# A two-layer hybrid trunk with experts: the order of the GLU, the left halves of the last products, and one more home for expert weights in each layer

## The chip, the core and the metric

The kernel runs on one core of a Trainium2 chip. The metric is the device time of one execution in microseconds; of the kernel before, the median of three runs is 741.11 us (740.82 to 744.07). All times in the profile are counted from the first instruction of one profiled execution.

## The reference

The input is x of 1 x 256 x 1024, float32. Two layers are applied, each of them a mixer and a mixture of experts, both added to the residual stream h, and a last RMS norm follows:

```python
for layer in range(2):
    hn = rmsnorm(h, norm_mix[layer])
    h = h + (mixer_ab if layer == 0 else mixer_cd)(hn, ...)
    h = h + hier_moe(rmsnorm(h, norm_ffn[layer]), ...)
return rmsnorm(h, norm_final)
```

`mixer_ab` is a matrix-memory LSTM with 4 heads beside a gated short convolution. `mixer_cd` is an S5 state space model beside HGRN2 with 4 heads. Its parts that matter here: z = gelu(S5 output), y_s5 = z * sigmoid(z @ w_glu + b_glu); o = head_rmsnorm(HGRN output) * silu(og), where og is the last 512 columns of the input projection; and [y_s5, o] @ w_out is the mixer's output. `hier_moe` computes 32 experts of 1024 x 256 (gate, up) and 256 x 1024 (down); each token takes the two best experts of its best group.

## The kernel before

Every engine has its own program, and semaphores order them. The 256 tokens are two blocks (b) of 128 rows. H holds the residual stream.

**Weights.** SyncE issues all large loads, in one fixed order: 14 half units of layer 0's input projection, 4 output units, 96 expert matrices, then layer 1's 10 half units (u, f, q, i, g, two each), the GLU matrix, 4 output units and again 96 expert matrices. Each is 1 MiB, 8 KB on each of 128 partitions. They go into a ring of 12 slots, taken in turn; a load waits until the slot's last user has signalled `done`. One slot is lent to the mixer of layer 1 for a while. Some expert matrices have a home outside the ring (`spare`, line 239): the units m = 8, 9, 10, 14, 16, 17 and 18 of layer 0, and the same and m = 6 of layer 1, in tables and arena parts that have served their purpose by then. `free_spare` (line 419) says what SyncE waits for before such a load. Such a home is used once in a layer. Raw S5 weights (b and c, with runs of 64 and 256 bytes) are loaded during layer 0's input projection (line 511), into the table ET.

**Experts.** They are worked through in 8 quads of 4. A quad takes 12 matrices: gate m = 12i to 12i+3, then up, then down. TensorE gathers the tokens of a quad (L1589), multiplies by gate and up (L1605), transposes, multiplies by down (L1637), in two halves of 512 columns, and combines the result into four PSUM banks, (block, half) each, which collect over all quads (L1650). ScalarE copies each half of the down result to Y (L631, L633). In the last quad the four down matrices are loaded as left halves and then right halves. TensorE does the left products when the left halves have landed and the right products when the right ones have; after both it combines: left half for both blocks, right half for both blocks. VectorE then adds the banks to H (`add_experts`, L1222), ScalarE squares a block of H over all 1024 columns with a running sum and takes the root (`norm`, L606 and L607), VectorE scales. Eight small products of ones (`keep_warm`) stand in the last quad before some waits for weights.

Between the quads of layer 0 the S5 tables are prepared (`preparation`): quad 1 waits for the raw S5 weights on VectorE, quad 5 builds masks.

**Output products.** The projections of a mixer's output are done in parts: ScalarE rounds a half unit of weights to its high part (`split_hi`, L686), VectorE subtracts for the low part (`split_lo`, L885), and the mix is split the same way (`mix_hi`, `mix_part`). TensorE does three products for each pair (L1544), 24 for a unit. Three buffers hold the high parts. In the last unit block 0 is finished first, then block 1: for each k both halves n. `add_out` (L904) adds two banks for each block.

**Layer 1's mixer** on TensorE: half units of the input projection, each in two parts, and between them the S5 steps and the eight levels of HGRN (L1883). After the last half unit come HGRN's output products (L1930 to L1933) into banks 2 and 3, GLU (L1921) into banks 0 and 1, the transposes of the head outputs (L1555) and the four output units. On ScalarE: the copy of the last half unit (og), Silu over it (L784), three splits, the copies of HGRN's output, the root of the head norm, four sigmoids (L797), the split of the mix. VectorE: gate weight (L893), squares of the heads, the head scale and product (L877, L880), the product with the sigmoids (L1471), splits.

## Time and profile before

| | us |
|---|---|
| median of 3 runs | 741.11 (740.82 to 744.07) |
| the profiled execution | 744.37 |
| its span, first to last instruction | 742.60 |
| TensorE busy in products | 625.6 (84%) |
| VectorE / ScalarE / GpSimd busy | 297.1 / 162.0 / 96.3 |
| mean granted TensorE clock | 0.939 |
| moved from and to HBM | 240.95 MB |

The chain of work that ended last, followed back from the last instruction, is TensorE for 47% of the span, DMA for 28% and VectorE for 14%. A wait in the profile names the work that ended it last. PE is TensorE, DVE VectorE, ACT ScalarE, SP SyncE; PEclk is the granted clock as a share of full speed. A busy share of the DMA is a mean over 16 engines, and a load has landed when the slowest of them is done with its part.

### The profile page before, as it was taken

What the parts mean: (1) busy time and instruction counts of PE and PEld (TensorE: products, weight loads), DVE (VectorE), ACT (ScalarE), POOL (GpSimd) and SP (SyncE); (2) the same over time, 40 slices, a digit from 0 to 9 for tenths busy, and PEclk for the clock granted to TensorE, in tenths of its full rate; (3) what the DMA queues carried; (4) which work ended last, traced back from release to release, by engine and by line L of the source; (5) the groups of instructions that cost most, each with busy time, mean ns of one, the idle gap of its engine ahead of it and who ended that gap; (6) DMA issues with size and microseconds to landing.
All of it is one profiled execution on the core that took longest, in us unless ns stands there. A gap on an engine that the chain in (4) does not pass through costs nothing.

```text
span 742.6 us, 13410 instructions
## 1 busy us (share of the span) xinstructions
PE 625.6 (84%) x5905; PEld 453.8 (61%) x5905; DVE 297.1 (40%) x698; ACT 162.0 (22%) x225; POOL 96.3 (13%) x65
## 2 busy tenths in 40 slices
PE   8999979999969587589699999889999676875974
PEld 6999977865525344346488787768755343442541
DVE  3802396671334254510319778646711110110102
ACT  4545344302200000030211134633100000000002
POOL 4786600000000000600000335000000000000000
PEclk9999999999998898899999999979999988979898
DMA  9989748769999999999992233755899999999992
GB/s 276 317 252 285 295 134 319 291 255 423 421 419 421 421 420 422 419 421 394 346 366 79 111 114 116 283 177 214 326 410 372 424 421 420 421 421 421 421 402 109
DMA packets 71383, 240.95 MB, mean 324 GB/s; under 512 B 15612, under 2 KB 40216, under 8 KB 47768
## 3 DMA queue, kind: packets, MB, share of 16 engines
q1 hardware_dynamic: 70168, 237.92, 82.7%
q10 hardware_dynamic: 1152, 2.11, 0.8%
q8 instruction: 50, 0.82, 0.4%
q14 instruction: 13, 0.11, 0.0%
HBM read 238.96 MB, written 1.05 MB: 323 GB/s over the span
## 4 chain that ended last, share of the span: by engine, by line
PE 47%; DMA 28%; DVE 14%; SPq 5%; ACT 2%; issue 2%; POOL 0%; POOLq 0%; DVEq 0%; ACTq 0%
DMA ring<-in_moe_w_up_dram 25%; PE pair L1605 10%; PE pair L1754 8%; PE pair L1516 5%; PE pair L1544 5%; PE pair L1637 3%; DMA ring<-in_moe_w_down_dram 3%; PE pair L1589 3%; SPq L460 2%; SPq L465 2%; PE bank L1544 2%; PE pair L1650 2%; PE pair L1519 1%; SPq L462 1%; PE pair L1838 1%
## 5 line engine op out<-in xcount | busy, mean ns | idle before, releaser
L1605 PE MATMUL pair<-ring,arena 128*32 128x256 f32 x1904 | 136.4, 432 | 67.6 <-DMA ring<-in_moe_w_up_dram 47.6
L1605 PEld LDWEIGHTS pair<-ring,arena 128*32 128x32 f32 x1904 | 77.4, 124 | 124.7 <-issue 96.6
L1189 DVE TENSOR_TENSOR arena<-arena,pair 128x256 f32<-128x256 f32 x16 | 6.7, 421 | 239.0 <-PE pair L1605 238.9
L1637 PE MATMUL pair<-ring,arena 128*32 128x512 f32 x464 | 58.6, 595 | 12.1 <-DMA ring<-in_moe_w_down_dram 4.3
L1589 PEld LDWEIGHTS pair<-arena,XN 128*128 128x128 f32 x512 | 58.4, 192 | 6.9 <-issue 5.8
L1589 PE MATMUL pair<-arena,XN 128*128 128x128 f32 x512 | 61.4, 278 | 1.0 <-DVE arena L1163 1.0
L1754 PE MATMUL pair<-hi_parts 128*128 128x256 f32 x208 | 60.1, 289 | 2.1 <-DVE arena L1320 2.1
L560 POOL TENSOR_TENSOR ring_lo<-ring,hi_parts 128x1024 fp32r<-128x1024 f32 x23 | 57.1, 2493 | 28.1 <-ACT hi_parts L686 27.8
L631 ACT ACTIVATE arena<-pair 128x512 f32<-128x512 f32 x16 | 9.6, 597 | 232.4 <-PE pair L1637 232.4
L686 ACT ACTIVATE hi_parts<-ring 128x1024 fp32r<-128x1024 f32 x42 | 43.8, 1054 | 41.0 <-PE pair L1754 19.4
L1754 PEld LDWEIGHTS pair<-hi_parts 128*128 128x128 f32 x208 | 40.6, 195 | 2.7 <-DVE arena L1320 2.3
L1754 PE MATMUL pair<-hi_parts,ring_lo 128*128 128x256 f32 x144 | 41.5, 288 | 0.0
L1754 PE MATMUL pair<-XT_lo,hi_parts 128*128 128x256 f32 x144 | 41.4, 288 | 0.0
L1637 PEld LDWEIGHTS pair<-ring,arena 128*32 128x32 f32 x464 | 16.9, 109 | 38.5 <-issue 27.0
L1516 PE MATMUL pair<-XT,ring 128*128 128x256 f32 x160 | 37.8, 394 | 0.0
L1181 DVE TENSOR_TENSOR arena<-pair,NW 128x512 f32<-128x512 f32 x32 | 21.9, 690 | 33.6 <-PE pair L1589 33.6
L1650 PE MATMUL pair<-arena 128*128 128x512 f32 x64 | 34.4, 618 | 0.0
L629 ACT ACTIVATE arena<-pair 128x256 f32<-128x256 f32 x16 | 6.1, 383 | 128.7 <-PE pair L1605 128.7
L1516 PEld LDWEIGHTS pair<-XT,ring 128*128 128x128 f32 x160 | 30.9, 197 | 5.2 <-issue 0.6
L1650 PE MATMUL bank<-arena 128*128 128x512 f32 x64 | 32.7, 592 | 0.0
L563 POOL TENSOR_TENSOR COS<-iota,s 128x2048 f32<-128x2048 f32 x1 | 3.6, 3608 | 213.3 <-DVE chmask L1150 213.3
L1544 PE MATMUL pair<-hi_parts,mix_parts 128*128 128x512 f32 x80 | 28.1, 417 | 2.9 <-DVE ring_lo L885 2.9
(439 smaller groups left out, 1021.3 us busy)
## 6 DMA issues: line engine op xcount, KB each, us to landing
ring<-in_moe_w_gate_dram SPq DMA_DIRECT2D x62, 1024.0 KB, 18.0
ring<-in_moe_w_up_dram SPq DMA_DIRECT2D x57, 1024.0 KB, 18.1
ring<-in_moe_w_down_dram SPq DMA_DIRECT2D x50, 1024.0 KB, 19.0
ring<-in_ab_w_in_dram SPq DMA_DIRECT2D x14, 1024.0 KB, 11.7
ring<-in_cd_w_in_dram SPq DMA_DIRECT2D x10, 1024.0 KB, 12.1
ring<-in_moe_w_down_dram SPq DMA_DIRECT2D x16, 512.0 KB, 14.8
ring<-in_ab_w_out_dram SPq DMA_DIRECT2D x4, 1024.0 KB, 9.5
arena<-in_moe_w_down_dram SPq DMA_DIRECT2D x4, 1024.0 KB, 6.9
```

The costliest lines, as they stand in the source:

```text
L460: sp.dma_start(columns(to, 0), columns(src(k, i * QE + r), 0)).then_inc(left_in, 16)
L465: sp.dma_start(columns(to, 1), columns(src(2, (NQ - 1) * QE + r), 1)).then_inc(landed, 16)
L560: pool.tensor_tensor(w_lo, w, w_hi.bitcast(F32), ALU.subtract).then_inc(lo_ready, 1)
L686: sc.activation(w_hi, w, ACT.Copy).then_inc(hi_ready, 1)
L1181: v.tensor_tensor(XG[:, 4 * g:4 * g + 4, :], bank[g][:, :].rearrange("p (c t) -> p c t", t=P), NW[:, 2 * layer + 1, 4 * g:4 * g + 4].unsqu ...
L1516: ins = mm(ps[g], w[:, c, g * P:(g + 1) * P], XT[:, c, :], start=c == 0, stop=c == KC - 1)
L1544: ins = mm(bank[first + 2 * bb + n][:, :], m, w[:, cut_n], start=start and k == 0 and j == 0, stop=stop and k == 1 and j == 2)
L1589: ins = mm(bank[c // 4][:, (c % 4) * P:(c % 4 + 1) * P], xc[:, b, c, :], S[:, b], start=b == 0, stop=b == NB - 1)
L1605: ins = mm((up_ps if k else gate_ps)[cols_of[r], :], XG[:, c, cols_of[r]], w[:, c, :], start=c == 0, stop=c == KC - 1)
L1637: ins = mm(bank[n][cols_of[r], :], HT[:, c, cols_of[r]], w[:, c, n * 512:(n + 1) * 512], start=c == 0, stop=c == 1)
L1650: ins = mm(bank[4 + 2 * b + n][:, :], Q[:, b], Y[:, n * 512:(n + 1) * 512], start=start, stop=stop)
L1754: ins = mm(ps[g], wt, xs, start=cx == 0 and m == 0, stop=cx == KC - 1 and m == 2)
```

## The change

1. Ten small tables (hnw, TT, iota_i, s5, mtmp, lvl_mask, prow, PT, row_i, lbc) are laid together in one tensor `late` of 2052 columns. Its first 2048 are a home for unit 12 of layer 1. The raw S5 weights go to hnw (b), TT and iota_i (c) and no longer to ET, which becomes a home for unit 6 of layer 0. They are loaded ahead of unit 14 of layer 0's experts, when the head products of layer 0 are done. The homes are now 6, 8, 9, 10, 14, 16, 17, 18 in layer 0 and 6, 8, 9, 10, 12, 14, 16, 17, 18 in layer 1.
2. Last quad: TensorE combines the left halves of both blocks before it waits for the right halves; VectorE adds them to H, and ScalarE squares them, before the right half's copy to Y. The sum goes into the bias of the root, whose square covers the right 512 columns only.
3. Last output unit: block 1 is finished half by half, and the addition waits for each half.
4. Layer 1's mixer: TensorE does GLU (now into banks 6 and 7) and HGRN's output products ahead of the second part of the last half unit; the transposes of the head outputs come after the first output unit, not before it. ScalarE and VectorE are reordered to match: three splits, the sigmoids, HGRN's copies and the S5 part of the mix stand ahead of the copy of the last half unit.
5. The program for experts with more tokens than a quad holds is adapted to the halves.

The diff, cut to its core:

```diff
-        TT = sb("TT", [P, 2, NH, 32])
+        late = sb("late", [P, 2052])
...
+        hnw = of_late(W2)
+        TTf, iota_i = of_late(2 * NH * 32), of_late(T, dt=I32)
+        TT = shaped(TTf, 2, NH, 32)
+        s5 = of_late(24, S5T)
+        mtmp, lvl_mask = of_late(6, 32), of_late(6, 32, dt=I32)
+        prow, PT = of_late(P), of_late(76)
+        row_i, lbc = of_late(32, dt=I32), of_late(6, NH)
         ident = sb("ident", [P, P])
...
-        bnat = shaped(ETf[:, 0:2 * S5T * GCH], 2, S5T, GCH)
-        cnat = shaped(ETf[:, 2 * S5T * GCH:4 * S5T * GCH], 2, NH, 64)
+        bnat = shaped(hnw, 2, S5T, GCH)
+        cnat = [shaped(t, NH, 64) for t in (TTf, iota_i.bitcast(F32))]
...
+        place = late[:, 0:UNIT]
+        spare = [{6: ETf, 8: GTf, 9: high[1], 10: high[2], 14: SINf, 16: COSf, 17: high[0], 18: XTf},
+                 {6: ETf, 8: GTf, 9: high[2], 10: high[1], 12: place, 14: high[0], 16: SINf, 17: COSf, 18: XTf}]
...
-                elif home is SINf or home is COSf or home is high[0]:
+                elif home is SINf or home is COSf or (layer == 0 and home is high[0]):
...
+                def state_weights():
+
+                    sp.wait_ge(hn_ready, NB)
+                    for k, w in enumerate((s5_b_re, s5_b_im)):
+                        wv = w[0].rearrange("(i a) s c -> a s i c", a=2)
+                        for gg in range(2):
+                            sp.dma_start(bnat[64 * gg:64 * gg + 64, k], wv[gg]).then_inc(bc_in, 16)
+                    for k, w in enumerate((s5_c_re, s5_c_im)):
+                        sp.dma_start(cnat[k], w[0].rearrange("(j g) c s -> (g c) j s", g=8)).then_inc(bc_in, 16)
+
                 for i in range(NQ):
                     for k in range(3):
                         for r in range(QE):
+                            if layer == 0 and (3 * i + k) * QE + r == 14:
+                                state_weights()
...
+                    if k in (2, 4):
+                        a.then(sc.activation(squares[k][b][:, 512:], H[:, b, 512:], ACT.Square,
+                                             accum_out=stat[:, j:j + 1]))
+                        sc.activation(rms[:, j:j + 1], stat[:, j:j + 1], ACT.Sqrt, bias=rms[:, 8 + k + b:9 + k + b],
+                                      scale=1.0 / D).then_inc(rms_ready, 1)
+                        continue
                     a.then(sc.activation(squares[k][b], H[:, b, :], ACT.Square, accum_out=stat[:, j:j + 1]))
...
+
+            def left_squares(layer):
+
+                k = 2 * layer + 2
+                for b in range(NB):
+                    j = 8 + k + b
+                    act.wait_ge(left_added, NB * layer + b + 1)
+                    a.then(sc.activation(squares[k][b][:, 0:512], H[:, b, 0:512], ACT.Square,
+                                         accum_out=stat[:, j:j + 1]))
+                    a.then(sc.activation(rms[:, j:j + 1], stat[:, j:j + 1], ACT.Identity, bias=cst[:, 0:1],
+                                         scale=1.0 / D))
 
...
                     act.wait_ge(*sems.count("down0", at))
                     sc.activation(Y[:, 0:512], bank[0][:, :], ACT.Copy).then_inc(sems.of("y"), 1)
+                    if last:
+                        left_squares(layer)
                     wait_down()
                     sc.activation(Y[:, 512:1024], bank[1][:, :], ACT.Copy).then_inc(sems.of("y"), 1)
...
                         sc.activation(uT[:, j, :].rearrange("p (k t) -> p t k", t=2), y_of(j), ACT.Gelu_apprx_tanh)\
                             .then_inc(gelu_ready, 1)
+                    for q in range(OUT1, OUT1 + 3):
+                        split_hi(q)
+                    for j in range(NH):
+                        if j < 2:
+                            act.wait_ge(glu_psum, 1)
+                        else:
+                            act.wait_ge(done[glu_at[0]], glu_at[1])
+                        sc.activation(glu_gate[:, j, :], bank[6 + j // 2][:, (j % 2) * T:(j % 2 + 1) * T], ACT.Sigmoid,
+                                      bias=PT[:, 64 + j:65 + j]).then_inc(glu_sig, 1)
+                    for b in range(NB):
+                        act.wait_ge(o_psum, b + 1)
+                        sc.activation(HN1[:, b], bank[2 + b][:, :].rearrange("p (h e) -> p h e", e=DH), ACT.Copy)\
+                            .then_inc(o_ready, 1)
+                        if b == 0:
+                            act.wait_ge(ys5_ready, NH)
+                            mix_hi(MT1, MT1_hi, 0, NH)
+                    head_rms(1)
...
-            act.wait_ge(ys5_ready, NH)
-            mix_hi(MT1, MT1_hi, 0, NH)
+            split_hi(OUT1 + 3)
...
             def add_out(first, s, use):
 
                 for b in range(NB):
-                    if b == 0:
-                        dve.wait_ge(out_psum, first // 4 + 1)
-                    else:
-                        dve.wait_ge(done[s], use)
                     for n in range(2):
+                        if b == 0:
+                            dve.wait_ge(out_psum, first // 2 + 1)
+                        elif n == 0:
+                            dve.wait_ge(out_psum, first // 2 + 2)
+                        else:
+                            dve.wait_ge(done[s], use)
                         hv = H[:, b, n * 512:(n + 1) * 512]
                         ins = v.tensor_tensor(hv, hv, bank[first + 2 * b + n][:, :], ALU.add)
                     ins.then_inc(h_ready, 1)
...
-                d.then(v.tensor_tensor(mi[0], row_i[:, :], iota_i[:, 0:32], ALU.bitwise_xor))
+                d.then(v.tensor_copy(mi[2], iota[:, 0:32]))
...
+                for b in range(NB):
+                    dve.wait_ge(left_acc, NB * layer + b + 1)
+                    add_experts(b, 0).then_inc(left_added, 1)
...
+            for q in range(OUT1, OUT1 + 3):
+                split_lo(q)
+            for j in range(NH):
+                dve.wait_ge(glu_sig, j + 1)
+                v.tensor_tensor(MT1[:, j, :], uT[:, j, :], glu_gate[:, j, :], ALU.mult).then_inc(ys5_ready, 1)
+
+            def o_wait(b):
+
+                if b == 1:
+                    mix_part(3, MT1, MT1_hi, MT1_lo, 0, NH)
+                dve.wait_ge(o_ready, b + 1)
+
+            head_squares(HN1, SQ1, o_wait)
+            h8 = HN1.rearrange("p b h e -> p (b h) e")
+            dve.wait_ge(hrms_ready, 2)
+            d.then(v.reciprocal(s5[:, 23, 0:8], s5[:, 22, 0:8]))
+            d.add(v.tensor_tensor(h8, h8, s5[:, 23, 0:8].unsqueeze(2).to_broadcast([P, NB * NH, DH]), ALU.mult))
             dve.wait_ge(so_ready, 1)
             dve.wait_ge(late_in, 16)
             gate_weight(SO1)
-            split_lo(OUT1)
-            head_squares(HN1, SQ1, lambda b: dve.wait_ge(o_ready, b + 1))
-            split_lo(OUT1 + 1)
-            head_scale(1, HN1, SO1)
-            for j in range(NH):
-                dve.wait_ge(glu_sig, j + 1)
-                v.tensor_tensor(MT1[:, j, :], uT[:, j, :], glu_gate[:, j, :], ALU.mult).then_inc(ys5_ready, 1)
-            split_lo(OUT1 + 2)
-            mix_part(3, MT1, MT1_hi, MT1_lo, 0, NH)
+            head_gate(HN1, SO1)
+            split_lo(OUT1 + 3)
             mix_part(4, MT1, MT1_hi, MT1_lo, NH, 2 * NH)
-            for q in range(OUT1 + 3, len(split)):
+            for q in range(OUT1 + 4, len(split)):
                 split_lo(q)
             add_out(4, *outs1[-1][1:])
             norm(3)
...
+                def products(b, n, k):
+
+                    t, cut_n = slice(b * P, (b + 1) * P), slice(n * 512, (n + 1) * 512)
+                    _, w_lo, w_hi = parts_of(q + k)
+                    m_hi, m_lo = mt_hi[:, 2 * pair + k, t], mt_lo[:, 2 * pair + k, t]
+                    for j, (m, w) in enumerate(((m_hi, w_hi), (m_lo, w_hi), (m_hi, w_lo))):
+                        ins = mm(bank[first + 2 * b + n][:, :], m, w[:, cut_n],
+                                 start=start and k == 0 and j == 0, stop=stop and k == 1 and j == 2)
+                    return ins
+
+                for k in range(2):
+                    pe.wait_ge(out_lo_ready, q + k + 1 - LATE)
+                    for b in ((0,) if stop else range(NB)):
+                        for n in range(2):
+                            ins = products(b, n, k)
+                    if not stop:
+                        ins.then_inc(half_used if k == 0 else done[s], 1)
+                if stop:
+                    ins.then_inc(out_psum, 1)
+                    for n in range(2):
+                        for k in range(2):
+                            ins = products(1, n, k)
+                        ins.then_inc(out_psum if n == 0 else done[s], 1)
 
             def head_transposes(k, hn, first):
...
 
                     pe.wait_ge(*sems.count("q", at))
                     for n in range(2):
-                        pe.wait_ge(*sems.count("y", at, n))
-                        for b in range(NB):
-                            ins = mm(bank[4 + 2 * b + n][:, :], Q[:, b], Y[:, n * 512:(n + 1) * 512],
-                                     start=start, stop=stop)
-                            if n == 1:
-                                signal(ins, b)
+                        combine_half(n, sems, at, start, stop, signal)
+
+                def last_down(at, weights, wait_loaded, finish):
+
+                    def signal(ins, b, n):
+                        ins.then_inc(main.of("acc_psum") if n else left_acc, 1)
+
+                    pe.wait_ge(*main.count("ht", at))
+                    keep_warm(WARM, bank[1])
+                    pe.wait_ge(left_in, 16 * QE * (layer + 1))
+                    down_half(0, main, weights, finish)
+                    pe.wait_ge(*main.count("q", at))
+                    combine_half(0, main, at, False, True, signal)
+                    for r in range(QE):
+                        wait_loaded(2, r)
+                    down_half(1, main, weights, finish)
+                    combine_half(1, main, at, False, True, signal)
...
 
 
+            def glu(j):
+                s, use = glu_at
+                w = unit(s, use).rearrange("p (k n) -> p k n", k=NH)
+                for k in range(NH):
+                    ins = mm(bank[6 + j // 2][:, (j % 2) * T:(j % 2 + 1) * T], w[:, k, j * P:(j + 1) * P], uT[:, k, :],
+                             start=k == 0, stop=k == NH - 1)
+                return ins
...
+                if n == 9:
+                    pe.wait_ge(gelu_ready, NH)
+                    glu(0)
+                    glu(1).then_inc(glu_psum, 1)
+                    glu(2)
+                    glu(3).then_inc(done[glu_at[0]], 1)
+                    hgrn_out()
                 project(halves_of(bank[n % 2]), s, use, kind not in "ig", (1,))
...
-            head_transposes(1, HN1, 2)
             pe.wait_ge(mix_lo_ready, 3)
             for n, (pair, s, use) in enumerate(outs1):
+                if n == 1:
+                    head_transposes(1, HN1, 2)
                 if n == 2:
                     pe.wait_ge(mix_lo_ready, 4)
                 out_parts(4, pair, s, use, OUT1 + 2 * n, n == 0, n == 3)
...
```

## Rows read from the trace of the kernel before

**Rows 1.** The page, second part: GB/s moved in 40 equal slices of the span.

```profile
GB/s 276 317 252 285 295 134 319 291 255 423 421 419 421 421 420 422 419 421 394 346 366 79 111 114 116 283 177 214 326 410 372 424 421 420 421 421 421 421 402 109
```

**Rows 2.** Windows: length, busy time (instructions) of each engine, PEclk, DMA share, GB/s.

```profile
152.00:156.00 4.00, 4.00 (x72) 2.45 (x74) 3.32 (x13) 0.00 (x0) 0.00 (x0) 1.00 0.00 2
...
156.00:157.00 1.00, 1.00 (x24) 0.63 (x20) 0.86 (x5) 0.38 (x1) 0.00 (x0) 1.00 0.39 57
...
484.00:488.00 4.00, 2.12 (x5) 1.74 (x6) 3.05 (x3) 2.60 (x4) 0.00 (x0) 0.50 0.85 301
...
562.00:563.00 1.00, 1.00 (x6) 0.44 (x3) 0.00 (x0) 0.49 (x1) 0.00 (x0) 1.00 0.26 107
```

**Rows 3.** Timeline of SyncE's DMA issues: start and length in us, line, operation, count.

```profile
50.01 7.24 SPq L514 DMA_DIRECT2D ET<-in_s_b_re_dram  x2
...
125.66 5.88 SPq L462 DMA_DIRECT2D ring<-in_moe_w_gate_dram  x2
...
136.76 0.33 SPq L462 DMA_DIRECT2D SIN<-in_moe_w_gate_dram  x1
...
156.00 0.33 SPq L462 DMA_DIRECT2D ring<-in_moe_w_up_dram  x1
...
188.00 1.75 SPq L462 DMA_DIRECT2D ring<-in_moe_w_down_dram  x4
...
562.38 1.88 SPq L462 DMA_DIRECT2D ring<-in_moe_w_down_dram  x4
```

**Rows 4.** Line 462: one load in each layer, and its time from issue to landing.

```profile
L462 SPq DMA_DIRECT2D ring<-in_moe_w_up_dram x1: 328/328/328, 179.5 to 179.5; - x1
...
DMA to landing us min/median/max: 14.0/14.0/14.0
...
L462 SPq DMA_DIRECT2D ring<-in_moe_w_up_dram x1: 328/328/328, 553.9 to 553.9; - x1
...
DMA to landing us min/median/max: 10.7/10.7/10.7
```

**Rows 5.** The chain that ended last, first and last output products of layer 1: start, length.

```profile
485.88 2.93 PE pair L1544 x6
...
505.52 2.79 PE pair L1544 x12
...
511.14 1.29 DVE H L904 x2
```

**Rows 6.** Timeline of TensorE and ScalarE, end of layer 1's experts.

```profile
725.44 1.92 PE L1637 MATMUL pair<-ring,arena 128*32 128x512 f32 x16
729.08 1.93 PE L1637 MATMUL pair<-ring,arena 128*32 128x512 f32 x16 [1.71 <-DMA ring<-in_moe_w_down_dram]
730.93 1.13 PE L1650 MATMUL pair<-arena 128*128 128x512 f32 x2
...
731.12 0.60 ACT L633 ACTIVATE arena<-pair 128x512 f32<-128x512 f32 x1 [3.09 <-PE pair L1637]
731.83 1.28 ACT L599 ACT_TABLE_LOAD   x1
...
735.13 1.06 ACT L606 ACTIVATE XN<-H 128x1024 f32<-128x1024 f32 x1 [1.80 <-DVE H L1222]
```

**Rows 7.** Timeline of TensorE, ScalarE and VectorE, end of layer 1's mixer.

```profile
465.49 3.72 PE L1519 MATMUL pair<-ring,XT 128*128 128x256 f32 x16
...
471.73 7.07 PE L1921 MATMUL pair<-arena,ring 128*128 128x256 f32 x32
481.59 1.97 PE L1555 MATMUL pair<-ident,arena 128*128 128x128 f32 x8 [2.79 <-DVE arena L880]
...
469.87 1.28 ACT L784 ACT_TABLE_LOAD   x1
471.16 1.06 ACT L784 ACTIVATE arena<-arena 128x1024 f32<-128x1024 f32 x1
...
472.25 1.23 DVE L893 TENSOR_TENSOR arena<-arena,hnw 128x1024 f32<-128x1024 f32 x1 [4.64 <-ACT arena L784]
```

210 lines of the change are left out of this document (87 added, 123 removed).

## The prediction

> **What bounds the kernel now.** I read the page's 40 slices first, then the DMA rate in windows, then SyncE's issues, then the timelines of the three places that the edits touch. The rate row [rows 1] shows two plateaus near 421 GB/s: the two expert stages, in which 96 matrices of 1 MiB stream in. There a matrix takes 1.0486 MB / 421 GB/s = 2.49 us, and nothing on TensorE shortens it. Between the plateaus the rate is 80 to 370 GB/s: TensorE, VectorE and ScalarE set the pace of the two mixers. So each edit has to be priced in the stage where it sits: an additional place helps only if the DMA engines then run dry nowhere later, and an early combine helps only behind the last landing.
>
> The stages join like this. In layer 0 SyncE has no free place until the first gate matrices are used, at 156.00, and the engines are empty until their next bytes, which begin within the next 1.3 us [rows 2, 3]; from there they are full up to the last landing. Layer 1 starts the same way after its mixer.
>
> **Layer 0, the eighth place.** ETf takes unit 6, so every ring unit behind it moves up by one, and one more matrix (unit 19) is issued before the first release instead of at it. It fits: 152 to 156 moves nothing [rows 2] and a matrix needs 2.49 us. What it must pass are S5's raw weights, now issued ahead of unit 14. Their issue took 7.24 us for the first two and some 12 us for six, behind a full queue [rows 3]; SyncE has 131.5 to 136.76 for it (the end of 125.66 + 5.88, up to the next issue) [rows 3]. If all 12 us are needed, unit 14 is issued at 143.5, and six matrices from there end at 143.5 + 1.2 + 15 = 159.7: then nothing is gained by the place. Behind an emptier queue the issue should be shorter, and up to 5 us more than the gap still leaves part of the gain. I take it as hidden.
>
> Does the gain of 2.49 us last? A home outside the ring is used once. Unit 32 waits in both kernels for quad 1's down products, at 188.00 [rows 3]. The unit before it (31) was issued at 179.5 and landed 14.0 us later, at 193.5 [rows 4], while bytes of a unit issued at 188.0 can flow from 189.2. So the slowest DMA engine has 4.3 us of work in hand there, and being 3.1 us ahead (2.49, and 0.65 below) leaves it busy. The faster engines finish earlier and may idle for 1 to 2 us. Bounds of the place: 1.2 and 2.49 us; I take 2.15.
>
> The other 0.65 us: the last output unit now finishes block 1's left half first, so one of the two 0.65 us additions (a pair takes 1.29 [rows 5]) runs under the last products. Norm, route and first release follow 0.65 us earlier. Layer 0 up to its last landing: **2.8 us**.
>
> **The end of each expert stage.** From layer 1 [rows 6]; layer 0 has the same pieces. Now the left halves' products run 725.44 to 727.4, the right halves' 729.08 to 731.0, then four combining products of about 0.9 us, the third of which ends at 733.8; two additions, and the square starts at 735.13. After the change the order is: left products until 727.4, ScalarE's copy 0.60 (to 728.1), two combining products (to 729.9), and only then the right products: 0.8 us later than their landing allows. They end at 731.85; copy to 732.6; one combining product to 733.6; one addition to 734.3; the square, over 512 columns, starts at 734.4 (the table load of 1.28 and its companion of 0.20 end at about 734.2, so ScalarE is just free). Start 0.7 us earlier, and the square itself is 1.06 - 0.60 = 0.46 us shorter: 1.2 us for block 0. Before it ScalarE has the left squares to do: two of 0.6, with their sums and small steps about 1.1 each, from 729.7 to 731.9. That ends as the right products do; if each takes 0.3 us more, the copy, and with it the end, is 0.6 late. Bounds: 0.3 and 2.0 us (the latter if TensorE's order cost nothing). I take **1.3 us in layer 0** (two squares in a row count there) **and 1.2 us in layer 1**.
>
> **Layer 1's mixer.** Now TensorE ends the last half unit at 469.2, does the HGRN products, then GLU from 471.73 to 478.8, and then mostly waits: 7.1 us until the first output product at 485.88, with the transposes of 1.97 us in between [rows 5, 7]. Those 7.1 us are ScalarE's sigmoids, VectorE's products and the splitting. After the wait the granted clock was 0.50 [rows 2], TensorE's level of 1.2 GHz: six products took 2.93 us where later twelve took 2.79 [rows 5]. At the later pace 96 products are 22.4 us; they took 25.2, so 2.8 us went to the low clock.
>
> After the change GLU (7.07) starts at 465.5 and ends at 472.6, HGRN's 2.5 to 2.7 us end at 475.3, and the half unit's 3.7 us at 479.0. The S5 part of the mix needs at most the same 7.1 us behind GLU: 479.7; and since three of the splits now run ahead of it, I get 477. TensorE therefore goes straight on at 479.0. The first unit's 24 products last until 484.6. The HGRN part starts from the half unit's end: copy 0.60, table load 1.28, Silu 1.06 (482.0), gate weight 1.23, first half of the head product 0.65: 483.9, and 484.5 for the second. That is just in time. Then transposes of about 1.8 us and 72 products: 484.6 + 1.8 + 16.8 = 503.2, where now it is 511.1. The fourth split follows on VectorE and is needed at 489.2; it comes at 485.8. Difference 7.9 us, and the 0.65 of the additions again: **8.5 us**. Behind ScalarE's new wait for HGRN's products are queued the head norm and the copy of the last half unit; nothing but the chain just summed waits for these. Bounds: 3 (below) and 9 us.
>
> At one point the Trainium skill speaks against this (ScalarE: Activation LUTs, "What ACT_TABLE_LOAD costs"): a switch of sets is said to cost a drain of about 1.38 us beside the load's 1.28. By that rule the chain gets one drain more behind the copy, the head product comes at 485.3, TensorE stalls 0.7 us and the sum is 0.7 us smaller. The trace has the load at 469.87, lasting 1.28, and the Silu at 471.16 [rows 7]: no drain shows, and I leave it out.
>
> **Layer 1, the ninth place.** Some 14 matrices (from unit 7 on, whose slot now comes free at 479.0) must be in before the first release at 530.4 - 8.5 = 521.9; 35 us of DMA time in 42.9. But what that wins is mostly lost again: unit 32's issue at 562.38 is set by TensorE, unit 31 (issued 553.9, landed 10.7 us later) ended at 564.6, and bytes of 32 can flow from 563.6 [rows 3, 4]. Only 1.0 us is in hand on the slowest engine, and the mean busy share is already 0.26 in that microsecond [rows 2]. Bounds 0 and 1.0; I take **0.7 us**. The ten tables in one allocation and the additional copy on VectorE in quad 5 (a 32-column operation under a wait of some 20 us for weights) cost nothing; without that cover it would be 0.2 us.
>
> **The sum.** 2.8 + 1.3 + 8.5 + 0.7 + 1.2 = 14.5 us. The profiled execution took 744.37 us (span 742.60), and would take 729.9. It lies 3.3 us above the median of the runs shown; taking the same terms from that median, 741.1 - 14.5 = 726.6 us.
>
> **Rivals.**
> 1. The HGRN chain becomes the wait. Nothing of it is pulled forward, so that it lasts from the half unit's end as now: 472.25 + 1.23 and the steps behind it end at 482.1, 12.9 us after 469.2 [rows 7]. Then the transposes start at 491.9, TensorE idles 7.3 us and restarts at the low clock for 2.8. The mixer gives 8.5 - 10.1, about nothing; time 741.1 - 4.4 = 736.7. Against it: the head norm no longer waits for the Silu in the new order. Half of this (a stall of 3 us with part of the low clock) gives 731.5. Together 0.20.
> 2. The places are hidden anyway: the state weights block SyncE in layer 0, and layer 1 gains nothing. Minus 2.15 and 0.7: 729.5. For it: 12 us of issue against a gap of 5. Chance 0.13.
> 3. Slower than before. The place is head product, transposes and the homes high[1], the new place and high[0], whose loads all wait for these transposes. Up to 1.7 us of lateness beyond 484.6 costs its own length; beyond it the low clock adds 2.8 us; and from 11.7 us on (14.5 - 2.8) the kernel is slower. At 15 us the last 11 matrices start at 501.4, need 27.4 us and miss the first release too: some 745 us. It takes a circle of waits that makes the chain twice as long as the one of 12.9 us. Chance 0.04.
> 4. A change within 0.5% (3.7 us, about what a measurement of this kernel can tell from none) needs rival 1 in full with rival 2: 739. Chance 0.04.
>
> The forecast itself has 0.59; its own range, from the bounds of the terms, is 724 to 729.5. The range with the neighbouring cases is 722.5 to 733. Faster 0.92, same 0.04, slower 0.04.
>
> **What would show it.** In the profile after: the empty stretch before the first release in layer 0 shorter by one matrix, state weights issued between 131 and 138; the last landing of layer 0 2.8 us earlier. In the first mixer output of layer 1 no clock of 0.5 and no idle time over 1 us between the half unit and the last output product; its end 8 us earlier, counted from the layer's start. Behind 562 (shifted) a larger hole in the DMA rate than now. At the ends the right products start 0.8 us after their landing. The prediction is wrong if TensorE waits for the transposes over 2 us, or if the DMA plateau of layer 0 gets a hole of over 3 us at quad 1.

## The result, and the profile of the changed kernel

The changed kernel takes 735.13 us (median of 4 runs, 733.7 to 735.34), the kernel before beside it 742.59 us (740.82 to 744.4). The ratio is 0.9899 with a 95% interval of 0.9869 to 0.993. Six more runs later gave 733.55 us and a ratio of 0.9881 (0.9854 to 0.9909). So it is faster, by 7.5 to 8.6 us or one per cent, and both intervals leave 1 out. I had predicted 14.5 us and a time of 726.6 us, at most 733: the size was wrong. The profiled executions are 744.37 us (span 742.6) and 735.27 us (span 733.5), 9.1 us apart, and these 9.1 us are what the sections below take apart.

From the page of the changed kernel, the rate in 40 slices, two rows on the DMA queues and the output's issue (KB each, median us from issue to landing). The rate row answers to [rows 1]:

```profile
GB/s 275 325 259 387 169 235 206 288 347 405 386 423 420 420 421 420 419 422 400 355 359 143 115 108 70 172 345 393 304 392 336 424 421 420 421 420 422 422 395 78
...
q8 instruction: 50, 0.82, 0.5%
...
out_dram<-XN ACTq DMA_DIRECT2D x2, 512.0 KB, 4.0
```

The two plateaus near 421 GB/s are as before, and between them the rate recovers sooner. The reader should stop at the last row: the output needs 4.0 us to land, where the same row of the kernel before says 2.7.

Windows of the changed kernel (busy time and instructions of each engine, then granted clock, DMA share, GB/s); they answer to [rows 2]:

```profile
152.00:156.00 4.00, 4.00 (x80) 2.45 (x76) 3.69 (x15) 0.38 (x1) 0.00 (x0) 1.00 0.42 176
...
184.00:188.00 4.00, 4.00 (x34) 1.35 (x27) 3.59 (x20) 1.05 (x2) 0.00 (x0) 1.00 0.87 367
188.00:192.00 4.00, 4.00 (x28) 1.70 (x30) 0.51 (x3) 3.23 (x7) 0.00 (x0) 1.00 0.88 315
364.00:368.00 4.00, 3.81 (x18) 3.82 (x19) 2.17 (x4) 0.00 (x0) 0.00 (x0) 0.50 1.10 355
...
548.00:552.00 4.00, 3.73 (x33) 1.28 (x34) 1.40 (x6) 0.60 (x1) 0.00 (x0) 1.00 0.36 150
552.00:556.00 4.00, 4.00 (x20) 1.63 (x24) 0.00 (x0) 0.60 (x1) 0.00 (x0) 1.00 0.75 256
```

In the kernel before, the stretch around unit 32 of layer 1:

```profile
560.00:564.00 4.00, 4.00 (x28) 1.50 (x21) 0.00 (x0) 1.19 (x2) 0.00 (x0) 1.00 0.79 272
564.00:568.00 4.00, 4.00 (x45) 1.85 (x47) 0.00 (x0) 0.00 (x0) 0.00 (x0) 1.00 0.93 349
```

Ahead of the first release of layer 0 the DMA engines now move 176 GB/s instead of nothing: the additional matrix is there. But there is a hole in front of unit 32. In layer 0, at 184 to 192, it is new (416 and 426 GB/s before). In layer 1 there was one before; it is deeper now, at 548 to 556.

The join of the layers, from the timeline of the changed kernel (start, length, engine, line, operation; in brackets the idle time before it and what ended it):

```profile
357.46 1.02 PE L1708 MATMUL bank<-arena 128*128 128x512 f32 x2
...
359.66 0.75 DVE L880 TENSOR_SCALAR XN<-H,rinv 128x1024 f32<-128x1024 f32 x1
...
360.60 0.75 DVE L880 TENSOR_SCALAR XN<-H,rinv 128x1024 f32<-128x1024 f32 x1
...
364.19 3.68 PE L1570 MATMUL pair<-ident,XN 128*128 128x128 f32 x16 [5.71 <-issue]
```

and the same place in the kernel before:

```profile
359.69 1.02 PE L1650 MATMUL bank<-arena 128*128 128x512 f32 x2
...
364.29 0.75 DVE L835 TENSOR_SCALAR XN<-H,rinv 128x1024 f32<-128x1024 f32 x1
...
365.39 3.62 PE L1503 MATMUL pair<-ident,XN 128*128 128x128 f32 x16 [4.68 <-DVE XN L835]
```

This is the largest part of the missing gain. Both norms are ready at 360.41 and 361.35, 3.7 us earlier than before (365.04). TensorE begins their transposes at 364.19, only 1.2 us earlier, after 5.71 us in which it waits for nothing that the profile shows ("issue"). Between these two points of TensorE's program lies only a test: the number of further experts is loaded, and a block for them, which is never needed with these inputs, is jumped over.

Layer 1's mixer, by the same view; it answers to [rows 5, 7]:

```profile
474.40 3.62 PE L1586 MATMUL pair<-ring,XT 128*128 128x256 f32 x16
...
477.67 0.58 PE L1604 MATMUL pair<-hi_parts 128*128 128x512 f32 x1
...
478.68 1.28 ACT L844 ACT_TABLE_LOAD   x1
...
479.97 1.06 ACT L844 ACTIVATE arena<-arena 128x1024 f32<-128x1024 f32 x1
...
483.44 1.04 PE L1626 MATMUL pair<-ident,arena 128*128 128x128 f32 x8
...
484.23 0.47 PE L1604 MATMUL pair<-hi_parts 128*128 128x512 f32 x1
```

No stall and no low clock: behind the last half unit TensorE goes straight into the first output unit, the transposes stand between the first and the second, and they take 1.04 us. The Silu starts 1.29 us after its table load began, so again no drain beside the load shows (the Trainium skill, ScalarE: Activation LUTs, "What ACT_TABLE_LOAD costs", has one of about 1.38 us).

The end of layer 1, which answers to [rows 6], and the landing of the last two right halves:

```profile
702.99 5.40 PE L1558 MATMUL pair<-ones 128*128 128x128 f32 x32 [2.60 <-DMA ring<-in_moe_w_up_dram]
708.32 3.66 PE L1676 MATMUL pair<-ring,arena 128*32 128x256 f32 x64
...
715.70 1.92 PE L1697 MATMUL pair<-ring,arena 128*32 128x512 f32 x16
718.43 1.10 PE L1708 MATMUL pair<-arena 128*128 128x512 f32 x2 [0.81 <-ACT arena L662]
719.37 1.02 PE L1708 MATMUL bank<-arena 128*128 128x512 f32 x2
720.32 1.92 PE L1697 MATMUL pair<-ring,arena 128*32 128x512 f32 x16
```

```profile
723.47 1.28 ACT L613 ACT_TABLE_LOAD   x1 [0.42 <-issue]
...
724.99 0.63 ACT L621 ACTIVATE XT<-H 128x512 f32<-128x512 f32 x1
...
727.58 1.75 ACTq L860 DMA_DIRECT2D out_dram<-XN  x2
727.66 1.29 DVE L884 SCALAR_TENSOR_TENSOR XN<-H,rinv,ET 128x1024 f32<-128x1024 f32 x1
```

```profile
L487 SPq DMA_DIRECT2D ring<-in_moe_w_down_dram x2: 1124/1146/1169, 706.0 to 707.2; - x2
...
DMA to landing us min/median/max: 11.1/11.2/11.2
```

The last right half landed at 707.2 + 11.2 = 718.4, but its products start at 720.32: the left combining products (718.43 to 720.3) stand ahead of them. The last norm ends at 728.95 and the span at 733.5, 4.6 us later; in the kernel before 3.1 us (739.51 to 742.6). The trace's DMA records show what goes with it: a packet of 16 KB of the instruction queue (the q8 of the page) lasts from 728.37 to 729.79, while the output's 4 KB packets begin at 728.45. The last nine of these follow one another 0.16 us apart up to 732.66, as on one engine alone; all others have ended by 731.3. I read this as one of the 16 engines having the instruction packet ahead of its share of the output; experiment 1 tests it. In the kernel before the last instruction packet ends at 737.4, 1.6 us ahead of the output's first byte.

The whole, measured in the two profiles, in us gained:

| Stretch | predicted | measured, and from what |
|---|---|---|
| up to layer 0's last up products | 2.8 | 2.5 (344.25 to 341.71) |
| from there to the norm of block 1 | 1.3 | 1.15 (20.79 to 19.64) |
| from the norm to TensorE's transposes | 0 | -2.5 (0.35 to 2.84) |
| to layer 1's first gate product | 8.5 | 9.3 (161.33 to 152.04) |
| to layer 1's last up products | 0.7 | -0.75 (191.34 to 192.09) |
| to the end of the last norm | 1.2 | 0.8 (21.46 to 20.63) |
| to the end of the span | 0 | -1.45 (3.1 to 4.57) |
| sum | 14.5 | 9.1 |

The first row agrees with the forecast by luck. Its 2.5 us are 0.6 us up to layer 0's first gate product (152.33 to 151.74) and 1.9 us of a shorter stretch behind it (191.92 to 189.98), and both scatter: in the profiles of the experiments below the last up products of layer 0 start between 338.8 and 343.9 (the run with the test in quad 7 left out), and in the kernel before without the block at 341.2.

### The profile page after: what moved, and what is told of

Same layout as the page of the kernel before. It is cut to its first block, busy times and chain, and to the rows that moved or that the text cites. A ratio compares the mean times of both kernels' runs of the same rounds, so it can differ in the third digit from the quotient of the medians.

```text
span 733.5 us, 13427 instructions
## 1 busy us (share of the span) xinstructions
PE 624.3 (85%) x5905; PEld 453.5 (62%) x5905; DVE 296.6 (40%) x699; ACT 164.4 (22%) x237; POOL 96.3 (13%) x65
## 4 chain that ended last, share of the span: by engine, by line
PE 49%; DMA 31%; DVE 13%; issue 2%; ACT 2%; SPq 2%; POOL 1%; ACTq 0%; DVEq 0%; POOLq 0%
DMA ring<-in_moe_w_up_dram 31%; PE pair L1676 11%; PE pair L1842 8%; PE pair L1583 5%; PE pair L1604 5%; PE pair L1697 3%; PE pair L1660 2%; PE bank L1604 2%; SPq L484 2%; PE pair L1708 2%; PE pair L1586 1%; PE pair L1558 1%; PE pair L1926 1%; PE pair L2005 1%; DVE XT L895 1%
## 5 line engine op out<-in xcount | busy, mean ns | idle before, releaser
L577 POOL TENSOR_TENSOR COS<-iota,late 128x2048 f32<-128x2048 f32 x1 | 3.6, 3608 | 212.5 <-DVE chmask L1202 212.5
## 6 DMA issues: line engine op xcount, KB each, us to landing
ring<-in_ab_w_in_dram SPq DMA_DIRECT2D x14, 1024.0 KB, 11.2
```

## The experiments

All times are medians; the ratio is to the kernel before, run beside. The times of one kernel lie 2 to 7 us apart from run to run, so differences under 1.5 us between two medians are read from the profiles rather than from the times.

**1. The block that is jumped over.** Left out on TensorE alone, on all engines, and on all engines of the kernel before:

```
-                pe.wait_ge(route_ready, layer + 1)
-                n_extra = pe.value_load(xid[0:1, XB:XB + 1], min_val=0, max_val=XB)
-                with pe.If(n_extra > 0):
-                    with pe.Fori(0, XQ) as i:
...
```

> The changed kernel, with the block of further experts (which is skipped for these inputs) and its test left out of TensorE's program in both layers; the other engines keep theirs. Theory A (code): in the changed kernel TensorE stands still for 5.71 us behind layer 0's last combining product, because it has jumped over that block and its next instructions are not there; norm block 0 was ready 3.8 us earlier. Then here the gap is about 2.0 us (the time until the norm of block 0 is ready), the last transpose ends about 3.7 us earlier and the kernel takes 731 to 732 us. Theory B (something else: the busy DMA engines, an ordering of VectorE's or a clock): the gap stays at 4.7 to 5.7 us and the time at 735. For the end of the kernel: if the 16 KB of instructions that pass one DMA engine at 728.7 in the changed kernel, ahead of the output, are TensorE's, the output needs 2.7 us to land again instead of 4.0, and the time is 1.3 us less still, 730.

> The changed kernel with the block of further experts left out on all engines. Theory A (TensorE's jump alone costs): as with the block left out on TensorE only, within 0.5 us. Rival: the jumps of VectorE and ScalarE cost as well, above all in the last norm, and this one is 1 to 2 us faster than the one with only TensorE's block left out.

> The kernel before with the block of further experts left out on all engines. There TensorE stood still for 4.68 us behind layer 0's last combining product, and the norm of block 0 was ready 1.7 us before it went on. Theory A: it gains 1.7 us there and nothing at the end (no instruction packet lies beside its output), so 1.5 to 2 us against the kernel before. Then the change as such is worth 9.1 + 3.7 + 1.3 - 1.7 = 12.4 us without the block, against 9.1 with it: about 3 us of the expected gain went to the jump and the instruction packet. Theory B: no gain from leaving the block out in either kernel, and the same 9 us between them.

Measured: 727.29 us (ratio 0.9796, 0.9771 to 0.982), 728.62 us (0.9802, 0.9777 to 0.9827) and 740.0 us (0.9966, 0.9951 to 0.9981). The first one's join and output:

```profile
358.16 2.10 PE L1570 MATMUL pair<-ident,XN 128*128 128x128 f32 x16 [2.00 <-DVE XN L880]
```

```profile
out_dram<-XN ACTq DMA_DIRECT2D x2, 512.0 KB, 2.7
```

TensorE now waits for the norm, 2.00 us instead of 5.71, no 16 KB instruction packet passes beside the join or the output, and the output lands in 2.7 us again. Theory B falls. The DMA records say more: in all four profiles in which TensorE jumps over the block at the join, a 16 KB instruction packet passes in this gap, and the transposes start 1.5 us behind its end (before 363.87 and 365.39, changed 362.67 and 364.19, again in the two profiles of experiments 7 and 8). The block on the other engines costs nothing that can be seen: 728.62 against 727.29 is no gain. The time is 2.7 us below the lowest that I expected (730), and only a part of that is explained below. In the kernel before the block cost 2.9 us in the medians, where I expected 1.5 to 2; in the profiles, from the last up products to the transposes, it was 1.5 us (21.15 to 19.66), and without the block these start 0.05 us behind the norm of block 0. Without the block in either kernel the change gives 740.0 - 728.6 = 11.4 us. The gain on the changed kernel (6.5 to 7.8 us) is more than jump (3.7) and output (1.45). What else differs between the profiles is the granted clock: the transposes and a projection 20 us later took 3.68 and 5.41 us in the changed kernel and 2.10 and 3.72 us here, 3.3 us in all (see 3).

**2. The test moved instead of left out.** Everything is computed as before; the rest of the stage stands in both branches. First ahead of the last quad's up products, then ahead of quad 6's:

```
+                pe.wait_ge(route_ready, layer + 1)
+                n_extra = pe.value_load(xid[0:1, XB:XB + 1], min_val=0, max_val=XB)
+                with pe.If(n_extra > 0):
+                    rest(parts)          # rest of quad 6, quad 7
+                    with pe.Fori(0, XQ) as i:
...
+                with pe.Else():
+                    rest(parts)
```

> The changed kernel with TensorE's test of the number of further blocks moved up: it stands ahead of the up products of the last quad, where TensorE waits some 10 us for weights; one branch holds the rest of the last quad and the further blocks, the other the rest of the last quad alone. Everything is computed as before. Theory A: the jump lies under the wait for weights, so the gap behind the last combining product in layer 0 falls to about 2 us and the time is that of the kernel without TensorE's block, 730 to 732 us. Rival: what costs is not the long jump but any branch, also the short one at the end of the branch taken: then the gap stays over 4 us and the time at 735.

> The changed kernel with TensorE's test moved up further, ahead of the up products of quad 6, where TensorE waits over 20 us for weights. In the run before this one (test in quad 7) the gap behind the last combining product fell to 2.2 us, but TensorE stood still for 5.6 and 5.3 us (issue) in front of the last up products of either layer, where only about 2 us were free, and its warm-up products then ran at the low clock: the last up products came 5 to 6 us late in layer 0 and 4 us late in layer 1. Theory A (a jump costs 5 to 6 us of TensorE wherever it stands): here it is covered by the 20 us of waiting, both layers' last up products come as in the kernel without TensorE's block, and the time is 727 to 729 us. Rival (the costly part is the code behind the jump being fetched piece by piece, so that each later stretch stalls as well): new stalls of some us with the name issue in quad 7, and the time stays over 732.

Measured: 738.8 us (0.9949, 0.9929 to 0.997) and 728.55 us (0.9817, 0.9794 to 0.984). In quad 7 I was wrong by 7 us. The join was mended, but from its timeline:

```profile
341.99 5.55 PE L1558 MATMUL pair<-ones 128*128 128x128 f32 x32 [5.64 <-issue]
347.47 3.66 PE L1676 MATMUL pair<-ring,arena 128*32 128x256 f32 x64
```

The jump cost 5.64 us here too, where less than that was free, and the warm-up products behind it ran at a mean granted clock of 0.66; the last up products came 5.8 us late (341.71 in the changed kernel), and in layer 1 it is the same (5.31 us of issue, 4.3 us late). In quad 6 the jump costs nothing:

```profile
360.37 2.10 PE L1570 MATMUL pair<-ident,XN 128*128 128x128 f32 x16 [1.99 <-DVE XN L880]
```

It is a near thing. I had expected over 20 us of waiting there, but TensorE's idle time ahead of quad 6's up products is 6.2 us in either layer, put down to the weights with and without the jump (6.27 and 6.17 us in layer 0): just longer than the jump.

**3. Filling the gap with warm-up products.**

```
+                    if k == 2 and b == 0:
+                        keep_warm(8, bank[3])
```

> As the run with the test in quad 6, with eight warm-up products of TensorE (2 us at full clock) put behind layer 0's last combining product, ahead of the transposes. In the profiles so far the 16 transposes took 3.6 us at a granted clock of 0.50 to 0.60 in four kernels and 2.1 us at 1.00 in two, and the projection some 20 us later 5.3 to 5.4 us against 3.7: 3.2 us together, with no difference in the program's order. Theory C (the idle time of 2 to 6 us in front of the transposes decides whether the clock falls): with the gap filled both are always at the full clock, and the time is 0.5 to 2 us less than its sibling's with a smaller spread. Rival (the clock falls by something that goes before, or by the run): the same median as its sibling, and still some profiles with 3.6 us.

Measured: 727.43 us (0.979, 0.977 to 0.981), range 725.73 to 728.22 against 726.97 to 730.54.

```profile
358.06 1.95 PE L1558 MATMUL pair<-ones 128*128 128x128 f32 x16
360.22 2.10 PE L1572 MATMUL pair<-ident,XN 128*128 128x128 f32 x16 [0.21 <-DVE XN L880]
```

Inconclusive. The transposes ran at full clock, but so they did in its sibling, and the projection 20 us later took 5.41 us at a lower clock (0.68) though nothing idle went before it. Over all profiles without warm-up products there, the transposes took 3.3 to 3.7 us in the six with 3.0 to 5.7 us of idle time ahead of them (both of the changed kernel: 3.68, clock 0.50, first window list above). In the eleven with 2.0 us they took 2.1 to 2.9, but 3.65 in one. So the low clock goes with the longer gap, and up to 1.6 us of what the jump costs may be this. No run fills the long gap, so the cause is not shown.

**4. The places.** Both undone, layer 1's undone (units 14, 16 and 17 stay where the change put them), layer 0's undone, each on the kernel with the test in quad 6; the first of the three:

```
-        spare = [{6: ETf, 8: GTf, ... 18: XTf},
-                 {6: ETf, ..., 12: place, 14: high[0], 16: SINf, 17: COSf, 18: XTf}]
+        spare = [{8: GTf, ... 18: XTf},
+                 {6: ETf, ..., 14: SINf, 16: COSf, 17: high[0], 18: XTf}]
```

> As the run with the test in quad 6, with the additional expert places undone in both layers (seven in layer 0, eight in layer 1, as before the change); S5's raw weights stay where the change put them. My prediction gave the places 2.15 and 0.7 us, so this should be 2.9 us slower than its sibling, 730 to 732. Rival (the loads in front of unit 32 were ahead of it anyway, and what the place gives in front of the first release is lost in the hole in front of unit 32): the same time as its sibling within 0.7 us, and no hole in the DMA rate at 184 to 192 us, where the changed kernel shows 367 and 315 GB/s and the kernel before 416 and 426.

> As the run with the test in quad 6, with the additional place of layer 1 undone (eight homes), that of layer 0 kept. Prediction's step: the ninth place gives 0.7 us. In the profiles the stretch from the first gate product of layer 1 to the last up products was 191.1 to 192.1 us in all kernels with or without the ninth place, but 193.8 us in the one with both places undone. If the place is worth nothing, the stretch is 191.1 to 192.1 and the time its sibling's; if the mixer's earlier end made it matter, 193.5 to 194 us, and the time 1.5 to 1.9 us more.

> As the run with the test in quad 6, with the additional place of layer 0 undone (seven homes), that of layer 1 kept. Prediction's step: 2.15 us. The profile with both places undone has its last up products of layer 0 at 341.56, its sibling at 341.60, though it reached its first gate product 1.5 us earlier; no hole at 184 to 192. If the place is worth its 2.15 us less the hole (about 1.2 us), the time is 0.5 to 1.5 us more than its sibling's. If nothing, the same, with no hole at 184 to 192 us.

Measured: 729.05 us (0.9833, 0.9806 to 0.986), 729.85 us (0.9814, 0.9796 to 0.9831) and 729.66 us (0.983, 0.9811 to 0.985), against 728.55 with both places. From the windows of the first:

```profile
184.00:188.00 4.00, 4.00 (x25) 1.53 (x18) 2.84 (x14) 2.53 (x5) 0.00 (x0) 1.00 1.00 418
188.00:192.00 4.00, 4.00 (x52) 1.94 (x54) 0.00 (x0) 1.75 (x4) 0.00 (x0) 1.00 1.01 422
```

Without layer 0's place there is no hole at 184 to 192, with it there is (367 and 315 GB/s in the changed kernel). So the place fills the stretch ahead of the first release and a part comes back in front of unit 32: at 421 GB/s the hole is 1.5 us of the matrix's 2.49. From the first gate product to the last up products layer 0 took 191.3 us on the mean of the four profiles without the place and 190.7 us on the fourteen with it (189.8 to 192.9; the run with the test in quad 7 is left out): 0.65 us, inside a scatter of 3 us, where I had 2.15. For layer 1 the same stretch took 193.8 and 194.0 us in the two profiles of the new order without the ninth place, and 191.4 to 192.2 us with it: 2.0 us. In the times the two places together are worth 0.5 us by the medians and 1.3 us by the means (728.5 against 729.8), with an error as large as that; I had expected 2.9.

**5. Layer 1's mixer in its old order,** with the new places:

```
-                if n == 9:
-                    pe.wait_ge(gelu_ready, NH)
-                    glu(0)
...
-                    hgrn_out()
+            hgrn_out()
+            pe.wait_ge(gelu_ready, NH)
+            glu(0)
...
+            head_transposes(1, HN1, 2)
```

> As the run with the test in quad 6, with the order of layer 1's mixer undone on TensorE, ScalarE and VectorE (HGRN's products and GLU behind the last half unit, head transposes ahead of the first output product); GLU keeps its new banks, the place in the late table waits for the S5 products too. In the profiles TensorE needed 145.7 us (before) and 143.3 us (before without the block) from the start of the transposes to the last output product, and 133.8 to 137.0 us in the changed order, the smaller number of each where the granted clock stayed at 1.00. Prediction's step: 7.9 us. So 8 to 9 us slower than its sibling: 736.5 to 737.5. Rival (a part of the gain in the mixer comes back in the hole that the earlier start opens in front of unit 32 of layer 1): 5 to 7 us slower, and the DMA rate behind layer 1's first release without its gap.

Measured: 737.85 us (0.9941, 0.9919 to 0.9963), 9.3 us slower than its sibling. From the transposes to the last output product it took 143.7 us, its sibling 133.9; of these 9.9 us, 0.8 are layer 0's last transposes at a lower clock (2.93 against 2.10 us). The halves of block 1 stay as changed here, so this stands against the 7.9 us of my sum. The mixer is worth somewhat more than I had summed, and it is most of the change.

**6. The early left combination undone, and a mixture of both orders.** First both halves' products and then the four combining products, squares over 1024 columns:

```
                     down_half(0, main, weights, finish)
-                    combine_half(0, main, at, False, True, signal)
                     for r in range(QE):
                         wait_loaded(2, r)
                     down_half(1, main, weights, finish)
+                    combine_half(0, main, at, False, True, signal)
```

then, together with the warm-up products, block 0's left half combined ahead of the right products and block 1's behind them:

```
-                    combine_half(0, main, at, False, True, signal)
+                    combine_half(0, main, at, False, True, signal, (0,))
...
                     down_half(1, main, weights, finish)
+                    combine_half(0, main, at, False, True, signal, (1,))
```

> As the run with the test in quad 6, with the early combination of the left halves undone on TensorE and ScalarE (both halves' products first, then the four combining products; squares over 1024 columns behind the table load, as before the change); VectorE keeps the left additions ahead of the right ones. In the changed kernel the right products of layer 1 started at 720.32, 1.9 us behind their last landing at 718.43, since the left combining products stood ahead of them. If TensorE's order costs more than the halved squares give, this is 0.5 to 1 us faster per layer, 1 to 2 us in all; if my prediction's 1.2 to 1.3 us per layer were right it is slower by 1.2 to 2.5 us less the 0.6 us that the early left additions keep per layer, so by about 1 us.

> The run with the warm-up products (test in quad 6), with another order at the end of both layers: TensorE combines the left half of block 0 ahead of the right products and that of block 1 behind them, where it waits 0.9 us for ScalarE's copy; ScalarE squares block 0 in halves and block 1 whole, behind the table load. In its sibling the right products of layer 1 started 1.4 us behind their last landing; here 0.4 us. Expected: right products and all behind them 0.9 us earlier per layer, of which 0.1 us may be lost at the whole square: 1.6 us less than its sibling, 725.5 to 726. Rival: ScalarE is the bound (left square, copy, table load and two squares in a row), and it is the same as its sibling or up to 0.5 us slower.

Measured: 730.27 us (0.9834, 0.9809 to 0.9859) and 726.97 us (0.9781, 0.9761 to 0.9801). Undone, the right products started 1.3 us earlier, yet the last norm ended 20.85 us behind the last up products, against 20.62: the early combination is worth 0.2 us in layer 1 over this variant, and 0.7 in layer 0 (18.77 to 19.45 up to the transposes). Against the real order before, which also lacks the early additions, it is 0.8. The mixture brought layer 1's right products 0.9 us forward as expected, but the last norm only 0.6 us (20.03), and layer 0 nothing: ScalarE, with its copy, table load and squares in a row, is nearly the bound (0.56 us idle ahead of the squares in layer 1). The time is 0.5 us below its sibling with the warm-up products, where I expected 1.6; that is inside the scatter. It is the lowest median of this study, 2.2% below the kernel before and under that of the changed kernel.

**7. What of the jump costs.** The load of the number moved to quad 6 with the test left in place; and, on the kernel with the test in quad 6, one more test over a long or a short block that is never run:

```
+            n_probe = pe.value_load(xid[0:1, XB:XB + 1], min_val=0, max_val=XB)
+            with pe.If(n_probe > 0):
+                keep_warm(400, bank[0])      # or 8
```

> The changed kernel, with only TensorE's load of the number of further blocks moved up to quad 6; the test and the jump over the block stay behind the last combining product. If the code behind the jump is what comes late, the gap there stays at 5 to 5.9 us and the time at 734 to 735.5. If the load of the number is the cost (it waits for a read of memory), the gap falls to about 2.2 us and the time to 728 to 730.

> The run with the test in quad 6, with one more test ahead of layer 1's first output product that jumps over 400 products (never run). The DMA engines are about a third busy there. If a long jump costs by itself, TensorE idles some 3 to 5 us behind the last half unit, where it now goes on at once; less than the 5.3 to 5.9 us measured under full DMA if the load of the DMA engines matters, the same if not.

> The same with a block of 8 products instead of 400, so the jump's aim lies close behind it. If the length of the jump decides, the gap is under 1 us; if every load and branch costs alike, the same gap as with 400 products.

> The run with the test in quad 6, with one more test, over a block of 8 products, behind layer 0's last combining product, where the DMA engines are full and the norm of block 0 is ready 2.1 us later. If a short jump is cheap, the transposes start 2.15 to 2.3 us behind the last combining product as in its sibling; if the branch as such costs under full DMA, 4 to 6 us behind.

Measured: 730.62 us (0.9834, 0.9791 to 0.9877), and one time each of 729.03, 728.37 and 728.41 us. The moved load, the far jump in the mixer (the sixth output product behind it included), the short jump in the mixer, and the short jump at the join, each from its own timeline:

```profile
361.54 3.37 PE L1570 MATMUL pair<-ident,XN 128*128 128x128 f32 x16 [4.71 <-issue]
```

```profile
470.09 0.47 PE L1604 MATMUL pair<-hi_parts 128*128 128x512 f32 x1 [0.32 <-issue]
...
472.87 0.39 PE L1604 MATMUL pair<-ring_lo,hi_parts 128*128 128x512 f32 x1 [1.39 <-issue]
```

```profile
468.10 3.62 PE L1586 MATMUL pair<-ring,XT 128*128 128x256 f32 x16
471.37 0.58 PE L1604 MATMUL pair<-hi_parts 128*128 128x512 f32 x1
```

```profile
360.46 2.09 PE L1574 MATMUL pair<-ident,XN 128*128 128x128 f32 x16 [1.99 <-DVE XN L880]
```

A short jump adds no idle time in the mixer, and at the join it fits, with its load, under the 1.99 us of waiting for the norm. The load of the number is 1.0 us of the 5.71; in the kernel before, with its other order of products, load and jump together were 4.68, and why is open. The rest belongs to the length of the jump: 4.7 us at the join, where the DMA engines are full. In the mixer (DMA share 0.37 from 469 to 472) it is a delay of 2.1 us up to the transposes (11.11 against 9.02 us behind the start of the half unit), less than the 3 to 5 us that I expected. It comes in pieces: five products are issued, then TensorE stalls again. The trace has 16 KB packets of the instruction queue there, from 467.55 to 468.45 and from 470.64 to 471.63. The first begins 2.2 us before the half unit's last product ends (469.77), at the join it comes 2 to 3 us behind the last combining product (the last at 358.48, the packet at 361.47). So a part of the jump is hidden in the mixer, and these runs do not show what the load of the DMA engines does to its cost. With the load moved, the gap fell to 4.71 us, under the 5 to 5.9 that I expected, and the time of 730.62 lies under the 734 to 735.5.

**8. The changed kernel once more,** without an edit:

> The changed kernel as it is, as the base of the comparisons. If its first four runs (733.7 to 735.3) are typical, the median is 734 to 735.5. If they lay high in a scatter of some 4 us, which the other kernels show as well (granted clock in the mixers), it is 731.5 to 733.5, and the jump and the instruction packet are worth 3 to 5 us and not 6.6 in the median. In the profile the gap behind layer 0's last combining product is 5.5 to 6 us and the output needs about 4 us to land in either case.

Measured: 733.55 us, 730.86 to 735.1, at the edge of the second of my two cases. The second profile repeats the first: 5.65 us of issue at the join, 3.9 us for the output. Over both sets the median of ten is 734.4 us, and the jump with what goes with it is worth some 6 us of it (728.55 with the test in quad 6). Of these the profiles give 3.7 us to the join and 1.45 or 1.2 us to the output; the rest is scatter and clock.

## Why the prediction was wrong, step by step

The gain of 14.5 us was wrong because of two costs that my sum didn't have, and two terms that were too large.

- **The step that failed first is the one that counted the end of layer 0's stage up to the norm and let TensorE follow at no cost.** In the kernel before TensorE started 0.35 us behind the norm of block 1, as if it followed it, but the norm of block 0 had been ready for 1.7 us: TensorE was late already, by a chain of its own (combining product, load of the number, jump, code). The edit made the norm 3.7 us earlier. The last combining product came 2.2 us earlier (360.71 to 358.48) and the gap behind it grew from 4.68 to 5.71 us, so TensorE started only 1.2 us earlier: 2.5 us lost. I named what is late next for ScalarE and VectorE, and not for the engine whose work the norm releases.
- **The output.** I took the last 3.1 us as fixed. They hold one DMA whose engines can be busy with something else; here TensorE's instruction packet, which goes with the block on TensorE (4.0 us to land with it, 2.7 without). The kernel before has the block too, but its packet ended ahead of the output. 1.45 us lost.
- **Layer 0's place** was mis-sized: 2.15 us against about 0.65. I had reckoned that the slowest engine's 4.3 us of work would cover unit 32's issue and that the others' idling of 1 to 2 us didn't count. The hole of 87% and 88% over 8 us shows that it does: 1.5 us at 421 GB/s. That is under the 3 us that I had named as a sign of being wrong, so this sign was set too wide. The pair of profiles in the table hides this, as said there.
- **Layer 1's ninth place** missed by sign: +0.7 predicted, -0.75 measured for the stretch. The runs show 2.0 us for the place itself. But the mixer that ends 9 us earlier leaves the loads ahead of the first release less time, and the place only pays that back. With the old mixer order and nine places the stretch was 192.1 us, with eight before 191.3. The DMA records show where it goes. In the kernel before, what was still to be moved behind the first gate product is 184.2 us at 421 GB/s, and 7.1 us of the stretch were lost to a lower rate; with the ninth place in the old order it is 181.5 and 10.7 us, and 2.5 of the 3.5 us of additional loss lie in the hole in front of unit 32. In the new order it is 187.0 and 7.0 us with eight places, 181.9 and 10.2 with nine. So the hole, for which my sum left 1.0 us of work in hand, takes back nearly the whole matrix. About 0.4 us of the changed kernel's stretch are warm-up products at a mean clock of 0.69 (702.99 to 708.39; the last up matrix, issued at 684.5, had landed 23.3 us later, at 707.8).
- **The stage ends** were close: 1.15 and 0.8 us for 1.3 and 1.2. The right products start 1.9 us behind their landing and not 0.8, since the last landing came 0.8 us closer to the up products, and TensorE's four products took their full 1.9 us.
- **The mixer** was right in its mechanism: 8.5 predicted, 9.3 in the profiles (8.7 up to the last output product and 0.6 behind it, for 7.9 and 0.65), and 9.3 against 7.9 in the times of the run that undoes the order alone. The HGRN chain (rival 1) didn't become the wait. 0.8 us more came from the transposes, which took 1.04 us and not 1.8.
- **State weights**: issued from 126.02 to 135.96, hidden as I had taken it. Rival 2 was right in part, by another way than mine: not SyncE blocked, but the hole behind.

Without the block the changed kernel took 727 to 729 us, near the forecast of 726.6. That is luck in part and doesn't save it: the kernel before is 2.9 us faster there too, and the gain is 11.4 us, not 14.5.

## What to carry to other kernels

A branch over a long block can be a wait of its own for the engine that jumps, 4.7 to 5.7 us here while weights stream in; put the test where that engine waits for data anyway, and longer than this (6.2 us was enough, quad 7 was not), with the rest of the work in both branches. And look in the profile for idle time put down to "issue" at every join. An earlier operand is worth nothing before that chain is counted. And a second place for loads ahead of a release pays only until the next release that another engine sets: reckon both.

## What the hardware showed beyond what I expected

- The far jump: 4.7 to 5.7 us of idle time with the load of the number, 4.7 without it, and 2.1 us behind running products in the mixer. TensorE goes on 1.5 us behind the end of a 16 KB instruction packet at the join, in four profiles, and 1.2 and 1.6 us behind it in the mixer. A short jump adds nothing that can be seen. The Trainium skill (Advanced Engine Details and Errata, "Control Flow Timing") has about 108 ns for a compare and branch: nothing here speaks against that for the short jump, and the far one costs over forty times as much. The same page's "ISA Cache" says that a line of code is 16 KB, which are 256 instructions; the 16 KB packets on the instruction queue agree.
- One such packet ahead of a part of the output goes with a tail of 1.4 us of output packets on what looks like one DMA engine (732.66 against 731.3), and the kernel ends with it.
- The same 16 transposes took 2.1 to 3.7 us by the granted clock, and the same projection 3.7 or 5.4 us with no idle time before it. What decides it in a given run is open.
